# The last gate block in three pieces instead of two, with its joins behind another block's finish

## What was changed

The last block is divided into 256, 128 and 128 columns (`CUTS`). TensorE makes three products for it, in banks 0, 1 and 2; there are six pieces in all instead of five, so one sigmoid, one finish and one store more. On VectorE the join of the first piece stood ahead of the finish of the 512-column block `gated_out(2)`; now it stands behind it, followed at once by the join of the second piece; the third join stands between the finishes of the first and the second piece.

```diff
-        GBLOCKS = ((0, 0, 0, WT), (0, 1, WT, D), (1, 1, WT, D), (1, 0, 0, S), (1, 0, S, WT))
+        CUTS = ((0, S), (S, S + P), (S + P, WT))
+        GBLOCKS = ((0, 0, 0, WT), (0, 1, WT, D), (1, 1, WT, D)) + tuple((1, 0, lo, hi) for lo, hi in CUTS)
...
-                    act.wait_ge(gjoined, (1, 3, 5, 6, 7)[i])
+                    act.wait_ge(gjoined, (1, 3, 5, 6, 7, 8)[i])
...
-                for half in range(2):
-                    gate_product(bank[half][:, 0:S], actT[:, GC:KC, P:S], gdif[:, :, half * S:half * S + S])
+                for i, (lo, hi) in enumerate(CUTS):
+                    gate_product(bank[i][:, 0:hi - lo], actT[:, GC:KC, P:S], gdif[:, :, lo:hi])
...
-                dve.wait_ge(pg_filled, 7)
-                v.tensor_tensor(gt[:, 1, 0:S], gt[:, 1, 0:S], bank[0][:, 0:S], ALU.add).then_inc(gjoined, 1)
+
+                def last_join(i):
+                    lo, hi = CUTS[i]
+                    dve.wait_ge(pg_filled, 7 + i)
+                    v.tensor_tensor(gt[:, 1, lo:hi], gt[:, 1, lo:hi], bank[i][:, 0:hi - lo], ALU.add).then_inc(gjoined, 1)
+
                 gated_out(2)
-                dve.wait_ge(pg_filled, 8)
-                v.tensor_tensor(gt[:, 1, S:WT], gt[:, 1, S:WT], bank[1][:, 0:S], ALU.add).then_inc(gjoined, 1)
+                last_join(0)
+                last_join(1)
                 gated_out(3)
+                last_join(2)
                 gated_out(4)
+                gated_out(5)
```

## The computation

```python
h = h + routed_moe(rms_norm(h, norm_ffn[i]), ...)
e = rms_norm(jnp.einsum('bsp,pd->bsd', p[i], w_ple[i]), ple_norm[i])
g = jax.nn.sigmoid(jnp.einsum('bsd,de->bse', rms_norm(h, ple_gate_norm[i]), w_ple_gate[i]))
h = h + g * e
```

## Where the time went without the edit

| | |
|---|---|
| time, median of 3 runs | 887.41 us (887.26 to 887.58) |
| time of the profiled execution | 887.82 us |
| its span in the profile | 886.1 us |
| TensorE busy | 875.7 us (99%) |
| VectorE busy | 524.3 us (59%) |
| ScalarE busy | 194.1 us (22%) |
| last VectorE instruction ends (timeline) | 883.22 us |

### Profiler output for the unedited kernel

How to read it: one execution, slowest core, us unless ns; L and a number is a source line. 1 busy time by engine, 2 the same in 40 slices (tenths; PEclk the granted TensorE clock), 3 DMA queues, 4 the chain that set the end, 5 groups by cost and what they waited for, 6 DMA issues and landing times.

```text
span 886.1 us, 21058 instructions
## 1 busy us (share of the span) xinstructions
PE 875.7 (99%) x9149; PEld 502.9 (57%) x9150; DVE 524.3 (59%) x987; ACT 194.1 (22%) x393; POOL 57.2 (6%) x80
## 2 busy tenths in 40 slices
PE   8999999999999999999999999999999999999997
PEld 7888754457555554465555555555455555555543
DVE  5666868996677877784434444534344434544457
ACT  1314200023245731151111011111111111111122
POOL 2011210242200000020000000000000000000010
PEclk9999999999999999999999999999999999999999
DMA  8644889855044169969999999999999999999911
GB/s 271 247 169 157 214 235 293 241 168 189 25 166 149 46 218 365 419 253 364 425 427 427 428 428 428 428 429 428 428 429 428 428 429 428 428 429 428 421 80 49
DMA packets 70244, 275.53 MB, mean 311 GB/s; under 512 B 11530, under 2 KB 15227, under 8 KB 45371
## 3 DMA queue, kind: packets, MB, share of 16 engines
q1 hardware_dynamic: 68032, 268.63, 75.8%
q0 software_dynamic: 2016, 6.29, 3.9%
q10 hardware_dynamic: 154, 0.06, 0.0%
HBM read 269.99 MB, written 1.84 MB: 307 GB/s over the span
## 4 chain that ended last, share of the span: by engine, by line
PE 95%; DVE 2%; ACT 1%; issue 1%; POOL 0%; DVEq 0%; POOLq 0%; ACTq 0%
PE bank L1568 25%; PE bank L1086 24%; PE bank L1549 13%; PE bank L1205 9%; PE bank L1519 5%; PE bank L1532 5%; PE bank L1677 3%; PE bank L1159 2%; PE bank L1063 2%; PE bank L1588 1%; PE bank L1477 1%; PE bank L1488 1%; PE bank L1405 1%; ACT arena L773 1%; PE bank L1267 0%
## 5 line engine op out<-in xcount | busy, mean ns | idle before, releaser
L1568 PE MATMUL bank<-arena 128*32 128x256 f32 x4096 | 227.2, 379 | 0.3 <-DVE arena L2311 0.3
L1568 PEld LDWEIGHTS bank<-arena 128*32 128x32 f32 x4096 | 132.8, 110 | 100.5 <-issue 18.6
L1086 PE MATMUL bank<-arena 128*128 128x512 f32 x344 | 153.8, 595 | 0.0
L1549 PE MATMUL bank<-arena 128*32 128x512 f32 x1024 | 116.5, 595 | 0.5 <-ACT arena L993 0.5
L1086 PEld LDWEIGHTS bank<-arena 128*128 128x128 f32 x344 | 63.7, 190 | 74.0 <-issue 73.8
L1205 PE MATMUL bank<-actT,arena 128*128 128x256 f32 x352 | 78.0, 380 | 0.0
L1205 PEld LDWEIGHTS bank<-actT,arena 128*128 128x128 f32 x352 | 66.0, 190 | 9.1 <-issue 0.4
L991 ACT ACTIVATE arena<-bank 128x256 f32<-128x256 f32 x32 | 12.3, 384 | 267.9 <-PE bank L1568 267.9
L2362 DVE COPY arena<-bank 128x512 f32<-128x512 f32 x32 | 22.1, 692 | 81.9 <-PE bank L1549 81.9
L2347 DVE SCALAR_TENSOR_TENSOR arena<-arena,gslot,bank 128x256 f32<-128x256 f32 x32 | 15.4, 480 | 90.0 <-ACT arena L991 90.0
L1086 PE MATMUL bank<-arena,actT 128*128 128x512 f32 x144 | 65.0, 595 | 0.0
(11 more groups left out here) (333 smaller groups left out, 1024.4 us busy)
## 6 DMA issues: line engine op xcount, KB each, us to landing
arena<-in_we_gate SPq DMA_DIRECT2D x32, 2048.0 KB, 14.5
arena<-in_we_up SPq DMA_DIRECT2D x31, 2048.0 KB, 16.0
arena<-in_we_down SPq DMA_DIRECT2D x29, 2048.0 KB, 14.3
arena<-in_w_in SPq DMA_DIRECT2D x16, 2048.0 KB, 9.5
arena<-in_w_in SPq DMA_DIRECT2D x6, 1024.0 KB, 7.4
arena<-in_we_down SPq DMA_DIRECT2D x6, 1024.0 KB, 8.1
arena<-in_w_branch_gdn SPq DMA_DIRECT2D x2, 2048.0 KB, 7.5
arena<-in_w_branch_fox SPq DMA_DIRECT2D x2, 2048.0 KB, 7.6
```

Source lines behind the costliest of these rows:

```text
L1086: ins = t.matmul(o[:, :], lhs[:, c, :], rhs[:, c, :], start=fresh and c == 0, stop=c == HC - 1, skip_group_check=not fresh)
L1549: ins = t.matmul(bank[4 + j][i * CAP:i * CAP + CAP, :], hidT[:, c, i * CAP:i * CAP + CAP], d_in[s][:, i % 2, c * D + WT * j:c * D + WT * j ...
L1568: ins = t.matmul(bank[4][i * CAP:i * CAP + CAP, m * DE:m * DE + DE], xg[:, c, i * CAP:i * CAP + CAP], gu_in[s][:, m, i % 2, c * DE:c * DE ...
```

## On the chip

Change in run time: +0.17%.

| | before | after |
|---|---|---|
| time, median of 18 runs each | 887.70 us (887.20 to 888.36) | 889.26 us (888.44 to 889.83) |
| time of the profiled execution | 887.82 us | 888.44 us |
| its span | 886.1 us | 886.7 us |
| TensorE busy | 875.7 us | 875.3 us |
| VectorE busy | 524.3 us | 524.4 us |

The kernel became slower by 1.56 us, a ratio of 1.0017 (95% interval 1.0011 to 1.0023, or 1.0 to 2.0 us). That lies within 0.2%, and the time of 889.26 us lies above the predicted range.

What follows compares the result with a forecast made beforehand. TensorE, 99% busy, bounds the kernel up to the last block's 256-column product; then VectorE's joins and finishes set the end. VectorE ending 1.2 us later, less perhaps 0.1 us for the store, gave 888.5 us, range 887.8 to 889.1.

Steps and rivals of the forecast that it cites:

- The join leaves a wait and a sigmoid gets onto the path: Last block: 512-column finish still ends at 881.18, the 256-column join about 881.52, then its 0.51 us sigmoid to about 882.1.
- VectorE ends 1.2 us later, by a sum of durations: End of VectorE: finish to 883.05, third join to 883.3, two finishes to 884.4, against 883.22 before.
- TensorE's passes of 128 columns don't matter: Last block: 16 passes at 0.12 us each end near 881.1, long before the third join.
- The way to over 0.2% slower: Last block: passes at 0.276 us each end at 883.6, giving 889.2 us; chance of over 0.2% slower 0.10.
- The level that the sum was added to: Starting time of the whole kernel before the change, taken as 887.41 us, the median of three runs.
- The smaller last store gives back 0.1 us: Behind the last finish: the last store carries half the bytes, worth perhaps 0.1 us.
- The sixth store is issued late: SyncE's queue at the end: the prediction put late issue of the additional store at nothing.

Runs made afterwards that it cites:

- second series of runs: The changed kernel as it is, measured again on one chip beside 33 runs of the kernel before: 889.09 us, ratio 1.0015.

## Review

### Why the prediction named the cause and missed the time

The main cause of the slowdown (889.26 us for 887.70) is the order on VectorE. The join of the first 256 columns was moved out of a wait that VectorE has in any case (for the sigmoid of the 512-column block) to a place behind that block's finish. With that, the sigmoid of the first piece, 0.52 us with 0.02 to 0.03 us on either side, came to lie on the path to the end. With the join moved and the last block still in two pieces, VectorE ended 0.66 us later, counted from the start of the 512-column finish (4.18 us for 3.52), and the kernel took 888.35 us for 887.67. With the join left in its place and the block in three pieces it was 0.38 us (3.90 for 3.52), and 888.08 us. Both together made 1.18 us, 0.14 more than the sum of the two: behind the two joins VectorE waited 0.38 us for the sigmoid with a 128-column join beside it, and 0.24 us with a 256-column one. Of the 1.18 us, then, 0.38 belongs to the third piece alone, 0.66 to the order alone and 0.14 to the two meeting. A further 0.07 us lies ahead of the finish: wherever the join was moved behind it, the finish began 0.82 us after its sigmoid had begun, and with the join ahead of it 0.75 us. From the start of that sigmoid VectorE's end thus came 1.25 us later (5.52 for 4.27).

Step by step:

- **The join leaves a wait and a sigmoid gets onto the path.** This held. The finish still had to wait for its own sigmoid, now for 0.86 us, so taking the join from ahead of it gained nothing there; it began 0.07 us later, counted from that sigmoid, where the prediction left it in its place.
- **VectorE ends 1.2 us later, by a sum of durations.** This held: 1.18 us from the start of the finish and 1.25 from the start of its sigmoid, in each of the two profiles of the changed kernel. One term was added up short: the last two finishes, of 128 columns, put at some 0.6 us each from 883.3, end at 884.5 us and not at 884.4; they took 1.17 us (from 882.80, where the third join ended, to 883.97). The 128-column sizes, which were extrapolated from 512 and 256 columns, came out as estimated: 0.29 us for an addition, 0.28 for a join, 0.34 to 0.35 for a multiplication. The Trainium skill, page "VectorE: DVE Perf Modes", section "The TRN2 errata — SBUF-src ops pay a fixed extra latency per instruction", gives an fp32 addition as (columns + 151) cycles at 0.96 GHz, found at 512 and 2048 columns; by it 128 columns would take an estimated 0.291 us and 256 an estimated 0.424. The trace agrees, with 0.292 and 0.426. It is part of why a third piece costs time by itself: two additions of 128 columns take 0.58 us, one of 256 takes 0.43.
- **TensorE's passes of 128 columns don't matter.** This held: 16 of them took 1.9 us, and all products were done at 880.47, 2 us before the third join began at 882.52. The way to over 0.2% slower, with passes of 0.276 us each, didn't occur. That its 889.2 us lies so near the 889.26 measured is chance.
- **The level that the sum was added to.** This failed, and it is the largest part of the miss that is known. The sum started from 887.41 us, the median of three runs; over 18 and over 33 runs the kernel before took 887.70 and 887.67 us. That is 0.3 us of the miss of 0.76 us (889.26 for 888.5). The range, 887.8 to 889.1, was drawn round the low level, and single runs of the changed kernel alone spread over 1.4 us (888.44 to 889.83).
- **The smaller last store gives back 0.1 us.** No run shows this term. From VectorE's last instruction to the end of the span it took 2.7 and 3.1 us in two profiles of the changed kernel and 2.8 in the one with three pieces and the join in its place, all with a last store of 64 KB; with a last store of 128 KB it took 2.9 us before, 2.9 with two pieces and the join moved, and 2.8 with the two small pieces in one store. That last kernel took 889.09 us, the same as the changed kernel in its series. Last stores of 64 KB landed 2.2 to 2.5 us after their issue, those of 128 KB 2.3 to 2.5. A credit of 0.1 us would be lost in this scatter, so it is not excluded either. The Trainium skill, page "DMA: Bandwidth & Descriptors", section "Anatomy of one DMA — SWDGE (gpsimd) path", says of transfers issued by GpSimd that some 2 us of each are fixed and mostly the wait for confirmation from memory, and that the rest grows with the bytes. The stores here, on SyncE's queue, look alike in the fixed part. A growth with the bytes is not to be seen in the kernel after, where the medians are 2.1 us for 64 KB and 2.0 for 256 KB (below); for these stores the measurement decides.
- **The sixth store is issued late.** The prediction put this at nothing. In the two profiles of the changed kernel the issue of the fifth store took 0.63 and 0.73 us on SyncE's queue, where the last two took 0.33 before the change, and the sixth began 0.12 and 0.22 us after VectorE's end, where the last store before the change began 0.03 us after it. In one other kernel with six stores, the one with the join in its place, it began 0.03 us after it, and its own issue took 1.13 us. Why these issues are longer is not shown.
- **What stays open.** With the true level and without the store credit, some 889.0 us was to be expected (887.70 + 1.25), and 889.26 was measured; in a second series of runs some 888.9 us was to be expected (887.67 + 1.25), and 889.09 was measured. Measured over the kernel before, that is 1.56 and 1.42 us, with intervals that begin at 1.0 and 0.5 us, so the 0.2 to 0.3 us beyond VectorE's 1.25 may be chance. They don't arise between the first large product, near 8 us, and the 512-column sigmoid, which took 870.65 to 870.67 us in all six profiles of the five kernels. What is left are the first 8 us and the time behind VectorE's end, and both differ between two profiles of the same kernel, by 0.8 and by 0.4 us. Of the two parts of the change alone, the times rose about as VectorE's stretch did (0.41 for 0.38 us, 0.68 for 0.66 us), each with an interval of about 0.8 us on either side.

The lines of the DMA view after the change, for the last 17 us (size of one, median us from issue to landing):

```profile
out<-arena SPq DMA_DIRECT2D x3, 256.0 KB, 2.0
out<-arena SPq DMA_DIRECT2D x1, 128.0 KB, 2.2
out<-arena SPq DMA_DIRECT2D x2, 64.0 KB, 2.1
```

The issues on SyncE's queue (start us, us): the last one before the change, and the last two after it.

```profile
883.25 0.33 SPq L646 DMA_DIRECT2D out<-arena  x1
```

```profile
883.42 0.63 SPq L647 DMA_DIRECT2D out<-arena  x1
884.09 0.43 SPq L647 DMA_DIRECT2D out<-arena  x1
```

### What to carry to other kernels

A small instruction that fits into a wait of its engine is free there, and its result is early; moved out of the wait it costs its own time and, if another engine works on the result, that engine's time too. Before a piece at the end is cut smaller, each instruction that it adds is to be counted with its fixed cost: here halving a 256-column piece took VectorE 0.38 us more, and a gain from the smaller last store was not to be seen. For a difference of a microsecond in 900, two profiles are best compared from an event that both reach by the same work, and the starting level is taken from more than three runs.

### What was not expected of the hardware

The same instructions ahead of the change reached the start of the 512-column finish at 879.27 us in one profile of the changed kernel and at 880.11 in another, and the time from VectorE's last instruction to the end of the span was 2.7 us in one and 3.1 us in the other. The two executions took 888.44 and 889.75 us. Between these two parts, the stretch on VectorE and ScalarE was 4.70 us in both, to the hundredth.

The first of these differences arises in the program's first 8 us. The first large product, a row of 256-column passes behind the transposes of the input, began here before the change, and here in the two profiles after it:

```profile
8.28 0.89 PE L1205 MATMUL bank<-arena 128*128 128x256 f32 x3 [0.60 <-DVE arena L1741]
```

```profile
7.80 1.32 PE L1206 MATMUL bank<-arena 128*128 128x256 f32 x5 [0.61 <-DVE arena L1742]
```

```profile
8.62 0.45 PE L1206 MATMUL bank<-arena 128*128 128x256 f32 x1 [0.20 <-DVE arena L1742]
```

From there to the start of the 512-column sigmoid (878.95, 878.45 and 879.29) it is 870.67, 870.65 and 870.67 us. In the profiles of the three other kernels it is 870.65 to 870.67 us as well. So these 870 us scattered by 0.02 us at most, and what an execution gained or lost in its first 8 us it kept. What differs in those 8 us is not shown: the transposes began at 4.97 or 4.98 us in all three.
